# Handing x over already turned, and starting the first projection by steps

## The edit

The host hands over two more layouts in place of the norm weights: `x_turned`, in which partition p holds feature k*128 + p of every token, eight steps k side by side, and `g_turned`, the norm weights as eight columns. The plain x is still loaded, for the squares and for the sum at the end, but behind the first weight chunks. ScalarE makes the hi part of a step as a scaled copy, VectorE the lo part in one operation. The first chunk is split in two halves, and the first projection waits for each step rather than for the turned halves of x. The counts of `featT_ready` fall by four where it is used later.

```diff
         @block.sync
         def _(sp):
-            sp.dma_start(acc[:, 0], x[0:P, :]).then_inc(sem("x_landed0"), 16)
-            sp.dma_start(acc[:, 1], x[P:2 * P, :]).then_inc(sem("x_landed1"), 16)
+            HALF_K = KD // 2 * SEQ
             for n, (_, _, nk, _, cols) in enumerate(HEAD):
+                if n < 2:
+                    c = slice(n * HALF_K, (n + 1) * HALF_K)
+                    sp.dma_start(tok_r[:, c], x_turned[:, c]).then_inc(sem(f"xT_landed{n}"), 16)
+                elif n < 2 + NM:
+                    sp.dma_start(acc[:, n - 2], x[(n - 2) * P:(n - 1) * P, :]).then_inc(sem(f"x_landed{n - 2}"), 16)
...
-                pe.wait_ge(sem("lo_ready"), 2 * i + (2 if ks[-1] == k0 + nk - 1 else 1))
+                pe.wait_ge(sem("lo_ready"), 2 * i + (2 if ks[-1] >= k0 + nk // 2 else 1))
...
-            pe.wait_ge(sem("ident_ready"), 1)
-            for m in range(NM):
-                pe.wait_ge(sem("xg_ready"), m + 1)
-                for k in range(KD):
-                    mm = turn(bank[2 * m + k // 4][:, (k % 4) * P:(k % 4 + 1) * P], xn[:, m, k * P:(k + 1) * P])
-                    if k % 4 == 3:
-                        mm.then_inc(sem("xgT_turned"), 1)
...
-            for m in range(NM):
-                pe.wait_ge(sem("featT_ready"), 2 * (m + 1))
-                split_part(unit(0), 0, range(KD // 2), (m,))
-            split_part(unit(0), 1, range(KD // 2, KD))
+            for k in range(KD):
+                pe.wait_ge(sem("x_lo"), k + 1)
+                split_part(unit(0), 2 * k // KD, (k,))
             project(1, O_Q + Q_LORA // 2)
...
         @block.scalar
         def _(act):
-            act.dma_start(g_attn, gain(attn_norm, D)).then_inc(sem("gain_landed"), 16)
-            act.wait_ge(sem("const_set"), 8)
+            act.dma_start(g_col[:], g_turned).then_inc(sem("gain_landed"), 16)
+
+            def x_hi(k):
+                act.activation(featT[0][:, k], xT_raw[:, k], ACT.Copy, scale=g_col[:, k:k + 1]).then_inc(sem("x_hi"), 1)
...
-            x_square(0)
...
-            for i in range(4):
-                act.wait_ge(sem("xgT_turned"), i + 1)
-                act.copy(featT[0][:, 4 * (i % 2):4 * (i % 2) + 4, (i // 2) * P:(i // 2 + 1) * P], v3(bank[i][:], 4))\
-                   .then_inc(sem("featT_hi"), 1)
-                if i == 1:
-                    split_hi(0)
...
+            act.wait_ge(sem("gain_landed"), 16)
+            act.wait_ge(sem("xT_landed0"), 16)
+            for k in range(KD // 2):
+                x_hi(k)
+            split_hi(0, 2)
+            act.wait_ge(sem("xT_landed1"), 16)
+            for k in range(KD // 2, KD):
+                x_hi(k)
             split_hi(1)
+            x_square(0)
             x_square(1)
             split_hi(2)
+            act.wait_ge(sem("const_set"), 8)
...
@@ vector
-            dve.wait_ge(sem("gain_landed"), 16)
-            for m in range(NM):
-                dve.wait_ge(sem(f"x_landed{m}"), 16)
-                tt(xn[:, m], acc[:, m], g_attn, ALU.mult).then_inc(sem("xg_ready"), 1)
...
-            for i in range(4):
-                turned_lo(i, 4 * (i % 2), i // 2, i, 0)
-                if i == 1:
-                    split_lo(0)
+            def x_lo(k):
+
+                dve.wait_ge(sem("x_hi"), k + 1)
+                stt(featT[1][:, k], xT_raw[:, k], g_col[:, k:k + 1], featT[0][:, k], ALU.mult, ALU.subtract)\
+                    .then_inc(sem("x_lo"), 1)
+
+            for k in range(KD // 2):
+                x_lo(k)
+            split_lo(0, (0,))
+            split_lo(0, (1,))
+            for k in range(KD // 2, KD):
+                x_lo(k)
```

More of the change, by code:

```diff
@@ L112, in chunk_index, with build @@
     return next(n for n, (w, k0, nk, c, _) in enumerate(HEAD) if (w, c) == (matrix, c0) and k0 <= k < k0 + nk)
-def build(nc, x, attn_norm, q_lat_norm, kv_lat_norm, ffn_norm, b1, b2, head_w, expert_w, rows, out):
+def build(nc, x, x_turned, g_turned, q_lat_norm, kv_lat_norm, ffn_norm, b1, b2, head_w, expert_w, rows, out):
     ctx = ExitStack()
@@ L147, in build @@
         acc = v3(acc_r[:], NM)
-        xn = v3(tok_r[:], NM)
+        xn, xT_raw = v3(tok_r[:], NM), v3(tok_r[:], KD)
         featT = v3(feat_s[:], KD), v3(ring_s[:, (RING - 1) * SLOT:RING * SLOT], KD)
         gates = v3(gate_r[:], NM)
-        g_attn, g_qlat, g_kvlat = gate_r[:, 0:D], gate_r[:, D:D + Q_LORA], gate_r[:, D + Q_LORA:D + Q_LORA + KV_LORA]
+        g_qlat, g_kvlat = gate_r[:, D:D + Q_LORA], gate_r[:, D + Q_LORA:D + Q_LORA + KV_LORA]
         qlat, kvlat = v3(lat_r[:, 0:NM * Q_LORA], NM), v3(lat_r[:, NM * Q_LORA:], NM)
@@ L191, in build @@
         eps = sb("eps", 1)
+        g_col = sb("g_col", KD)
         ssq = sb("ssq", 64)
@@ L441, in _ @@
             project(3, O_DQ)
+            pe.wait_ge(sem("ident_ready"), 1)
             for m in range(NM):
@@ L591, in _ @@
             for m in range(NM):
-                pe.wait_ge(sem("featT_ready"), 5 + m)
+                pe.wait_ge(sem("featT_ready"), 1 + m)
                 split_part((bank[6], bank[7]), chunk_index("w_bd", 0, 0), range(HD), (m,))
@@ L600, in _ @@
             split_product((bank[4], bank[5]), (chunk_index("w_bd", 0, HALF),))
-            pe.wait_ge(sem("featT_ready"), 8)
+            pe.wait_ge(sem("featT_ready"), 4)
             def turn_half(src, h, done, ready):
@@ L617, in _ @@
             n = chunk_index("w_out", 0, 0)
-            pe.wait_ge(sem("featT_ready"), 10)
+            pe.wait_ge(sem("featT_ready"), 6)
             split_part((bank[0], bank[1]), n, range(KD // 2), (0,))
@@ L621, in _ @@
             split_part((bank[0], bank[1]), n, range(KD // 2), (1,))
-            pe.wait_ge(sem("featT_ready"), 12)
+            pe.wait_ge(sem("featT_ready"), 8)
             split_product((bank[0], bank[1]), (n + 1,))
@@ L783, in x_square, with split_hi @@
                    .then_inc(sem("x_squared"), 1)
-            x_square(0)
-            def split_hi(i):
+            def split_hi(i, halves=1):
                 n = SPLIT[i]
@@ L792, in split_hi @@
                 _, _, nk, _, cols = HEAD[n]
-                act.copy(split_views(i)[0], slot(n, nk * cols)).then_inc(sem("hi_ready"), 1)
-            for i in range(4):
-                act.wait_ge(sem("xgT_turned"), i + 1)
-                act.copy(featT[0][:, 4 * (i % 2):4 * (i % 2) + 4, (i // 2) * P:(i // 2 + 1) * P], v3(bank[i][:], 4))\
-                   .then_inc(sem("featT_hi"), 1)
-                if i == 1:
-                    split_hi(0)
+                for a in range(halves):
+                    c = slice(a * nk * cols // halves, (a + 1) * nk * cols // halves)
+                    ins = act.copy(split_views(i)[0][:, c], slot(n, nk * cols)[:, c])
+                    if a == halves - 1:
+                        ins.then_inc(sem("hi_ready"), 1)
+                    else:
+                        ins.then_inc(sem("first_hi"), 1)
+            act.wait_ge(sem("gain_landed"), 16)
[6 more added lines that the diff above has]
+                x_hi(k)
             split_hi(1)
+            x_square(0)
             x_square(1)
             split_hi(2)
+            act.wait_ge(sem("const_set"), 8)
             act.wait_ge(sem("x_squared"), NM)
@@ L811, in project_copy @@
                    .then_inc(sem("unit_copied"), 1)
-            act.wait_ge(sem("xgT_turned"), 4)
             for u, c0 in enumerate((O_Q, O_Q + Q_LORA // 2, O_KV)):
@@ L1076, in split_lo @@
                 hi, lo = split_views(i)
-                dve.wait_ge(sem("hi_ready"), i + 1)
+                if i == 0 and halves == (0,):
+                    dve.wait_ge(sem("first_hi"), 1)
+                else:
+                    dve.wait_ge(sem("hi_ready"), i + 1)
                 for a in halves:
@@ L1201, in _ @@
                         for m in range(NM):
-                            turned_lo(m, 0, m, m, 4)
+                            turned_lo(m, 0, m, m, 0)
                     head_out(s - 1)
@@ L1213, in _ @@
             for m in range(NM):
-                turned_lo(2 + m, 4, m, 2 + m, 4)
+                turned_lo(2 + m, 4, m, 2 + m, 0)
             dve.wait_ge(sem("gates_ready"), NM)
@@ L1229, in _ @@
                 for m in range(NM):
-                    turned_lo(2 * h + m, 4 * h, m, 4 + 2 * h + m, 8)
+                    turned_lo(2 * h + m, 4 * h, m, 4 + 2 * h + m, 4)
             split_lo(26)
@@ L1417 @@
     a = {name: np.ascontiguousarray(value)[0] for name, value in inputs.items()}
-    laid = {name: a[name] for name in ("x", "attn_norm", "mla_q_lat_norm", "mla_kv_lat_norm", "ffn_norm", "b_mlp1", "b_mlp2")}
+    laid = {"x": a["x"],
+            "x_turned": np.ascontiguousarray(a["x"].reshape(SEQ, KD, P).transpose(2, 1, 0)).reshape(P, KD * SEQ),
+            "g_turned": np.ascontiguousarray(a["attn_norm"].reshape(KD, P).T)}
+    laid |= {name: a[name] for name in ("mla_q_lat_norm", "mla_kv_lat_norm", "ffn_norm", "b_mlp1", "b_mlp2")}
     laid["head_w"] = head_weights({"w_in": a["w_in"], "w_uq": a["mla_w_uq"], "w_ukv": a["mla_w_ukv"],
```

## What the kernel has to compute

```python
def rms_norm(x, g):
    xf = x.astype(jnp.float32)
    y = xf * lax.rsqrt(jnp.mean(xf * xf, axis=-1, keepdims=True) + NORM_EPS)
    return (y * g.astype(jnp.float32)).astype(x.dtype)
...
        xn = rms_norm(h, attn_norm[i])
        proj = xn @ w_in[i]
        q_lat, kv_lat, k_pe, dq, dk, dv, gate_a, gate_b = jnp.split(proj, split_points, axis=-1)
        ...
        h = h + merged @ w_out[i]
        h = h + moe_ffn(rms_norm(h, ffn_norm[i]), w_router[i], b_router[i],
                        w_mlp1[i], b_mlp1[i], w_mlp2[i], b_mlp2[i])
```

## Baseline

| what | value |
|---|---|
| median of 3 runs | 1176.91 us (1176.73 to 1178.52) |
| the profiled execution | 1176.03 us, span 1174.1 us |
| TensorE (PE) busy | 1116.0 us, 95% of the span |
| VectorE, ScalarE, GpSimd busy | 305.0, 206.8, 36.1 us |
| DMA | 438.55 MB, mean 374 GB/s; 370 GB/s in the first of 40 slices, 421 or 422 in nearly all from the twelfth on |
| chain that ended last | PE 45%, the queue of SyncE (SPq, waits of L237 to issue expert loads) 38%, DMA 12% |

### Its profile

The page is one execution under the profiler, slowest core; times in us unless marked ns, Lnnn a source line. Parts: engine busy times, 40 slices in busy tenths (PEclk is TensorE's granted clock), DMA queues, the critical chain, the costliest instruction groups (busy, mean ns, idle before and its releaser), DMA issues.

```text
span 1174.1 us, 13641 instructions
## 1 busy us (share of the span) xinstructions
PE 1116.0 (95%) x5144; PEld 510.5 (43%) x5144; DVE 305.0 (26%) x550; ACT 206.8 (18%) x352; POOL 36.1 (3%) x44
## 2 busy tenths in 40 slices
PE   6999999999999999999999898989898989898986
PEld 6867788744343434343433332324242424242423
DVE  5566766511211202111112111111111111111111
ACT  5646565411010101000010000000000000000000
POOL 1005310000000000000000000000000000000000
PEclk9999999989999999999999999999999999999999
DMA  9654238889999999999999999999999999999995
GB/s 370 224 192 142 73 108 334 347 323 422 389 421 419 421 421 421 422 422 421 422 422 423 422 422 421 423 421 422 422 422 422 422 422 422 422 421 422 422 422 208
DMA packets 61613, 438.55 MB, mean 374 GB/s; under 512 B 6864, under 2 KB 6992, under 8 KB 9456
## 3 DMA queue, kind: packets, MB, share of 16 engines
q1 hardware_dynamic: 60768, 433.56, 90.3%
q10 hardware_dynamic: 816, 4.59, 1.0%
HBM read 437.08 MB, written 1.05 MB: 373 GB/s over the span
## 4 chain that ended last, share of the span: by engine, by line
PE 45%; SPq 38%; DMA 12%; issue 3%; ACT 1%; DVE 1%; ACTq 0%; DVEq 0%
SPq L237 37%; PE bank L712 13%; PE bank L406 12%; DMA ring<-in_expert_w 11%; PE bank L724 8%; PE bank L678 2%; PE bank L389 2%; PE bank L755 2%; PE bank L631 2%; PE bank L462 1%; PE bank L498 1%; PE bank L473 1%; SPq L292 1%; DMA gate_r<-in_attn_norm 0%; PE bank L753 0%
## 5 line engine op out<-in xcount | busy, mean ns | idle before, releaser
L712 PE MATMUL bank<-ring,feat_r 128*64 128x512 f32 x1504 | 336.3, 596 | 8.6 <-DMA ring<-in_expert_w 8.6
L712 PEld LDWEIGHTS bank<-ring,feat_r 128*64 128x64 f32 x1504 | 102.5, 137 | 232.7 <-issue 200.3
L724 PE MATMUL bank<-ring,soft_r 128*64 128x512 f32 x768 | 177.4, 599 | 15.3 <-DMA ring<-in_expert_w 15.3
L1326 DVE TENSOR_SCALAR gate_r<-bank 128x512 f32<-128x512 f32 x32 | 22.1, 692 | 463.0 <-PE bank L712 463.0
L406 PE MATMUL bank<-ring_s,feat_s 128*128 128x512 f32 (+2 forms) x448 | 135.7, 385 | 2.5 <-DVE ring_s L1080 2.3
L724 PEld LDWEIGHTS bank<-ring,soft_r 128*64 128x64 f32 x768 | 50.8, 136 | 123.4 <-issue 86.8
L1026 ACT ACTIVATE gate_r<-gate_r 128x512 f32<-128x512 f32 x32 | 20.1, 630 | 387.9 <-DVE gate_r L1326 387.9
L406 PEld LDWEIGHTS bank<-ring_s,feat_s 128*128 128x128 f32 x448 | 80.4, 188 | 17.7 <-issue 5.2
L406 PE MATMUL bank<-ring_s 128*128 128x512 f32 (+2 forms) x224 | 84.3, 376 | 0.0
L1342 DVE COPY soft_r<-bank 128x512 f32<-128x512 f32 x16 | 11.1, 692 | 269.1 <-PE bank L724 269.1
L1080 DVE TENSOR_TENSOR ring_s<-ring,ring_s 128x1024 fp32r<-128x1024 f32 (+2 forms) x56 | 67.1, 1230 | 25.3 <-ACT ring_s L793 25.2
(11 more groups left out here) (205 smaller groups left out, 763.1 us busy)
## 6 DMA issues: line engine op xcount, KB each, us to landing
ring<-in_expert_w SPq DMA_DIRECT2D x284, 1024.0 KB, 26.2
latT_r<-in_expert_w SPq DMA_DIRECT2D x24, 1024.0 KB, 27.1
qka_r<-in_expert_w SPq DMA_DIRECT2D x24, 1024.0 KB, 27.4
v_r<-in_expert_w SPq DMA_DIRECT2D x24, 1024.0 KB, 27.7
lat_r<-in_expert_w SPq DMA_DIRECT2D x24, 1024.0 KB, 29.6
ring<-in_head_w SPq DMA_DIRECT2D x23, 1024.0 KB, 4.8
ring<-in_head_w SPq DMA_DIRECT2D x7, 768.0 KB, 8.1
gate_r<-in_expert_w ACTq DMA_DIRECT2D x2, 1024.0 KB, 6.3
```

What stands on the lines that cost most here:

```text
L712: mm = pe.matmul(b[e * SLOTS:(e + 1) * SLOTS, :], xT[:, k, e * SLOTS:(e + 1) * SLOTS], w[:, e, g, :], start=False, stop=(k == KD - 1), ski ...
L724: mm = pe.matmul(bank[4 + h][e * SLOTS:(e + 1) * SLOTS, :], aT[k // 4][:, k % 4, e * SLOTS:(e + 1) * SLOTS], w[:, e, h, :], start=(k == 0) ...
L1326: ts(glu[:, f], bank[2 * f][:], LIMIT, None, ALU.min).then_inc(sem(f"glu_ready{f}"), 1)
```

## Expected

TensorE was taken to run without a gap from the first projection on, and its progress to release the expert loads. A start 4.3 us earlier less 1.7 us for cold matmuls gave 2.6 us, so 1174.3 us, range 1172.3 to 1176.0 us.

## On the chip

The edit hardly moved the run time (-0.28%).

| what | before | after |
|---|---|---|
| median of 20 runs each | 1177.72 us (1176.24 to 1181.18) | 1174.41 us (1173.18 to 1177.43) |
| ratio | | 0.9972, 95% interval 0.9964 to 0.9979 |
| the profiled execution | 1176.03 us, span 1174.1 us | 1176.79 us, span 1174.9 us |
| first product of the first projection | 13.98 us | 10.14 us |
| DMA | 438.55 MB | 439.07 MB |

The change takes 3.3 us off, 0.28%; by the interval that is 2.5 to 4.2 us. The median of before was 1176.91 us over the three runs known when the prediction was made.

The account below looks back on a forecast made before the run.

Parts of the forecast that it names:

- cold start: First projection: the first three or so microseconds of matmuls run at half pace, giving back about 1.7 us.
- Nearly the whole head moves with it: Expert phase: TensorE's progress releases its loads, so a shift of the head reaches the end nearly whole.
- The new chain ahead of the projection: Ahead of the first projection: landing, scaling and splitting let TensorE start near 9.7 us, 4.3 us earlier.
- The way to the other side: Front: later plain x delays splits of chunks 2 and 3, TensorE stalls, 1179.5 us; chance of slower 0.06.

## Review

### Why the prediction was right in direction and time, and where a term was off

The prediction was 1174.3 us, 2.6 us less than before, from a start 4.3 us earlier and 1.7 us given back to a cold TensorE, that is, one whose clock is still at its lower level. Measured were 1174.41 us against 1177.72 us, 3.3 us less. The main cause of the gain is the earlier start of the first projection: its first product begins at 10.14 us where it began at 13.98 us, 3.84 us earlier (1.4 us because turned x landed at 5.2 us and the broadcast of the norm weights at 6.6 us, 2.4 us because the chain from there to the first product takes 4.9 us in place of 7.3 us). It began at 10.14 to 10.24 us in four of the five traces with the changed front; in the fifth, products of constants put ahead of it were still running.

That 1174.3 and 1174.41 us agree to 0.1 us is luck in part. The prediction counted from 1176.91 us, the median of three runs, and over twenty runs that became 1177.72 us; the gain was larger than forecast by 0.7 us, and the two nearly cancel. Within the gain, a start that came 0.4 us later than forecast and a cold start that the old kernel shares work against each other.

**Nearly the whole head moves with it.** Right. Behind the front the head runs in the same steps: from the transposes behind the fourth projection to the last products of the head it takes 177.3 or 177.4 us in eight traces of both kernels and their variants, and from the second bias product in the first expert pair to the end of the span 918 to 920 us. Between them lies the router. In the two traces in which both kernels had a cold front, and products of constants in TensorE's pauses kept the clock up through the router, the lead was 3.86 us at the first product, 3.77 us at those transposes and 3.80 us at that bias product.

**The new chain ahead of the projection.** The prediction added up the landing of turned x, ScalarE's table load, four scaled copies and the split of half a chunk to 9.7 us; the first product came at 10.14 us. Turned x landed at 5.2 us as estimated, the table load took its 1.28 us, and the rounding and subtracting of the half chunk 0.73 and 0.97 us. Off was the scaling by ScalarE of four steps of 256 columns: 1.70 us where 1.4 us was forecast, 492 ns for each copy. At the pace of a 1536-wide cast (1.48 us) the 1024 columns would take 0.99 us, so the four starts cost 0.7 us where 0.4 us had been allowed.

**The cold start, the step that was mis-sized.** The prediction charged 1.7 us to the new kernel and nothing to the old, on the ground that the old transposes did the warming outside the projection. The mechanism is there: with 36 products of constants right ahead of the projection of the changed kernel, the stretch from its first product to the transposes took 34.2 us where it had taken 36.98 us, on the same operands. But both halves of the term were off. In the new kernel the stretch took 36.98, 35.64 and 37.07 us in three traces of the same front, 1.4 to 2.9 us more than the 34.2 us at full pace. The prediction had put the low pace at about three microseconds; it lasted about 3 us in one of the traces and about 6 us in the two others. (Three microseconds at 320 ns in place of 173 ns give back 1.4 us; the 1.7 us would need 3.7.) And the old kernel pays as well: in one trace its stretch took 34.22 us, in another, with the front untouched, 36.98 us, though in both TensorE had worked on transposes for 3.65 us and then paused for 2.30 us. The prediction rested on the one trace in which it didn't pay. The cold start is thus no cost of the change alone, and only the difference of the two sides comes off the 3.84 us. How often each side pays, two and three traces don't settle. As an estimate: the new side pays 2.4 us on the mean of its three traces, and the old kernel's median (with the router's pauses filled) fell by 1.5 us (1.0 us over the runs of like granted clock) when five products were put into the pause ahead of its projection, which is a hint only, as the intervals overlap; that leaves 2.5 to 3.0 us of the 3.84 us, against the 3.3 us measured.

**The router.** The prediction had TensorE run without a gap from its first product on, and put nothing down for the router, where it pauses for 0.55 to 1.11 us at a time. Its granted clock falls to 0.50 there, and the bias products take 1.4 us more when it falls before them (3.37 us) than when it falls behind them (1.98 us). This blurs single executions, but it does not make the gain: between runs with the same mean granted clock the two kernels differ by 3.1 us (at 0.995, medians of 9 and 13 runs) and by 3.7 us (at 0.993, 5 runs each). Whether the change makes the longer fall rarer stays open.

**The way to the other side.** The fear was that plain x, loaded later, delays ScalarE's squares and with them the splits of the next chunks, so that TensorE stalls. In the two traces of the changed kernel it does not stall. But the danger is real: with products of constants in TensorE's pauses both ahead of the projection and in the router, TensorE waited 0.7 us for the third chunk, whose split stood behind the square of the half of x that landed at 15.1 us, and the old and the changed kernel, both filled like this, differed by 1.9 us rather than the 3.8 us of the start. The slow first matmuls hide it, so part of what a warm TensorE could bring at this front is already lost to the new order of the loads.

### What to carry to other kernels

Ask what TensorE did before the first product on both sides of a change, and take a cold start as something that both may pay: a few microseconds of other work with a pause behind it do not warm it surely, and one trace shows one throw of the dice. Where a kernel's executions spread by more than a change is worth, judge by medians, compare runs of the same mean granted clock, set traces side by side only where their clocks are alike, and use fixed marks in several traces (when a given product starts) to see at which stage executions part. Moving a load back is free only as long as what waits for it is slow; the next speed-up at the same place can run into it.

### What the runs showed that was not expected

- A pause of 2.30 us behind 3.65 us of transposes left TensorE at full pace in one execution (34.22 us for the stretch) and at half pace in another (36.98 us).
- The granted clock reads 1.00 at the front although the pace is 320 ns per 384-column matmul in place of 173 ns; in the router it reads 0.50 where the pace halves (gather 6.2 us in place of 3.6 us).
- A scaled copy of 128x256 by ScalarE takes 492 ns and VectorE's multiply and subtract of the same size 480 ns, while a 1024-wide activation takes 1.06 us.
- 36 float32 products of 128x128 are 72 pieces, and took 10.09 us from a cold start.
